# The first feed-forward product of a one-core kernel by Strassen's scheme

### What is the reference?

```python
xn   = rmsnorm(x, norm1_g)
proj = xn @ w_in                     # then a gated conv and a gated delta rule give mixed
h    = x + mixed @ w_o
f    = jnp.square(jax.nn.relu(rmsnorm(h, norm2_g) @ w_up)) @ w_down   # 1024 -> 4096 -> 1024
y    = rmsnorm(h + f, final_g)
```

### What was edited?

Rows are taken in two groups of four and five row tiles, and each group goes through all eight chunks (16 turns; the weights are loaded once for each group). In a turn the up product is cut into halves in all three dimensions, and seven products of halves, with 256 hidden columns, 512 inputs and 256 or 320 rows each, stand for eight. VectorE makes four sums of weight pieces for each turn and six sums of row pieces for each group; the sums are then split into hi and lo as before. Some products add onto others in PSUM; four partial results are kept in SBUF by ScalarE (keep), and VectorE adds the others to them (join). Relu and square are one VectorE instruction for each block of 128 hidden columns and half a group's rows. A turn's down product covers the group's row tiles and begins with k tiles 2 and 3 of two outputs. The turned rows are first copied to SBUF and split later. The last row tile is normed in two halves, and the semaphores of an earlier store are used again. Cut to its core:

```diff
+        GROUPS = ((0, 4), (4, RT))
+        HALF = tuple((b - a) * P // 2 for a, b in GROUPS)
+        FIRST = tuple(a * P for a, b in GROUPS)
+        TURNS = len(GROUPS) * NFC
+        group = lambda t: t // NFC
+        tiles_of = lambda t: GROUPS[group(t)][1] - GROUPS[group(t)][0]
+        U11, U12, US2, US1, US3, US4, U22, UD = range(8)
+        PER = 11
+        number = lambda t, j: PER * t + j
+        unit = lambda t, j: NU + number(t, j)
+        slot = lambda t, j: number(t, j) % 4
+        downs = lambda t: sum(2 * tiles_of(n) for n in range(t))
...
+        x_of = [[B[g][0][0], B[g][1][0], x_val[g][2], x_val[g][3], x_val[g][4], B[g][1][1], x_val[g][6]] for g in range(2)]
...
+        U_BANK, Z_BANK, Y_BANK = 4, 2, 0
+        PROD_BANK = (U_BANK, Z_BANK, U_BANK, Y_BANK, U_BANK, Y_BANK, U_BANK)
+        NEW = (True, True, False, True, False, False, False)
+        made = lambda t, i, m: 14 * t + 2 * i + m + 1
+        BLOCKS = [(m, 0, 1, m) for m in range(2)] + [(2 + m, 1, 4, m) for m in range(2)] + \
+                 [(m, 1, 5, m) for m in range(2)] + [(2 + m, 0, 6, m) for m in range(2)]
+        BLOCK_BANK = [Z_BANK + m for m in range(2)] + [U_BANK + m for m in range(2)] + \
+                     [Y_BANK + m for m in range(2)] + [U_BANK + m for m in range(2)]
+        KEPT = ((0, 0, 0, 0), (2, 0, 1, 4), (3, 2, 1, 2), (6, 2, 0, 6))
...
+            def weight_sum(t, n):
+                tensor = nc.vector.tensor_tensor
+                if n == 1:
+                    dve.wait_ge(raw_ready[0], 32 + 16 * (2 * t + 1))
+                    dve.wait_ge(raw_ready[1], 32 + 16 * (t + 1))
+                    ins = tensor(s1, pieces(r21), pieces(r22), ALU.add)
+                if n == 2:
+                    dve.wait_ge(raw_ready[3], 32 + 16 * (2 * t + 1))
+                    dve.wait_ge(s_made, 4 * t + 1)
+                    ins = tensor(s2, s1, pieces(r11), ALU.subtract)
+                if n == 3:
+                    dve.wait_ge(lo_done, unit(t, U11) + 1)
+                    ins = tensor(pieces(r11), pieces(r11), pieces(r21), ALU.subtract)
+                if n == 4:
+                    dve.wait_ge(lo_done, unit(t, U12) + 1)
+                    dve.wait_ge(s_made, 4 * t + 2)
+                    ins = tensor(pieces(r12), pieces(r12), s2, ALU.subtract)
+                ins.then_inc(s_made, 1)
...
+            def row_sum(g, n):
+                tensor = nc.vector.tensor_tensor
+                (b11, b12), (b21, b22) = B[g]
+                val = x_val[g]
+                if n == 1:
+                    dve.wait_ge(copied, 2 * GROUPS[g][1])
+                    ins = tensor(val[2], b22, b12, ALU.subtract)
...
+                ins.then_inc(t_made, 1)
...
+            def join(t, pair_):
+                w = HALF[group(t)]
+                for q in (2 * pair_, 2 * pair_ + 1):
+                    k, half, i, m = BLOCKS[q]
+                    val = block_at(a_val, t, k, half)
+                    dve.wait_ge(kept, 8 * t + kept_for[q])
+                    dve.wait_ge(prod, made(t, i, m))
+                    nc.vector.tensor_tensor(val, ps[:, BLOCK_BANK[q], 0:w], val, ALU.add).then_inc(joined, 1)
+            def relu_square(t, pair_):
+                for q in (2 * pair_, 2 * pair_ + 1):
+                    k, half, _, _ = BLOCKS[q]
+                    val = block_at(a_val, t, k, half)
+                    if q < 6:
+                        dve.wait_ge(joined, 6 * t + q + 1)
+                    else:
+                        dve.wait_ge(kept, 8 * t + kept_for[q])
+                    nc.vector.scalar_tensor_tensor(val, val, 0.0, val, ALU.max, ALU.mult).then_inc(relu_sq, 1)
+            def rest_hidden(t, pair_):
+                for q in (2 * pair_, 2 * pair_ + 1):
+                    k, half, _, _ = BLOCKS[q]
+                    dve.wait_ge(a_hi_done, 8 * t + q + 1)
+                    nc.vector.tensor_tensor(block_at(a_lo, t, k, half), block_at(a_val, t, k, half),
+                                            block_at(a_hi, t, k, half).bitcast(F32), ALU.subtract).then_inc(a_lo_done, 1)
...
         def scalar(act):
...
+            for t in range(TURNS):
+                if t:
+                    split(t, US2)
+                keep(t, 0)
+                if t:
+                    split(t, US1)
                 else:
+                    round_x(0, 4)
+                split(t, US3)
+                round_hidden(t, 0)
+                split(t, US4)
+                if t in (0, NFC):
+                    round_x(group(t), 5)
+                keep(t, 1)
+                if t == 0:
+                    copy_turned(7)
+                if t in (0, NFC):
+                    round_x(group(t), 6)
+                split(t, U22)
+                keep(t, 2)
+                split(t, UD)
+                round_hidden(t, 1)
+                split(t, UD + 1)
+                round_hidden(t, 2)
+                split(t, UD + 2)
+                keep(t, 3)
+                round_hidden(t, 3)
+                split(t, UD + 3)
+                if t == 0:
+                    copy_turned(8)
+                if t == NFC - 1:
+                    for i in range(4):
+                        round_x(1, i)
+                if t < TURNS - 1:
+                    split(t + 1, U11)
+                    split(t + 1, U12)
+                if t == NFC - 1:
+                    round_x(1, 4)
...
         def vector(dve):
...
+            row_sum(0, 1)
+            row_sum(0, 2)
+            weight_sum(0, 1)
+            weight_sum(0, 2)
+            rest_x(0, 0)
+            rest_x(0, 1)
+            scale(6)
+            rest_x(0, 2)
+            rest(0, U11)
+            weight_sum(0, 3)
+            rest(0, U12)
+            weight_sum(0, 4)
+            rest(0, US2)
+            rest(0, US1)
+            row_sum(0, 3)
+            add_x(7)
+            mean_of(7)
+            add_x(8)
+            scale(7)
+            row_sum(0, 4)
+            rest_x(0, 3)
+            row_sum(0, 5)
+            row_sum(0, 6)
+            rest_x(0, 4)
+            for t in range(TURNS):
+                if t:
+                    rest(t, US2)
+                    rest(t, US1)
+                else:
+                    rest(t, US3)
+                join(t, 0)
+                relu_square(t, 0)
+                if t:
+                    rest(t, US3)
+                rest_hidden(t, 0)
+                rest(t, US4)
+                if t == 0:
+                    mean_of(8)
+                if t in (0, NFC):
+                    rest_x(group(t), 5)
+                    rest_x(group(t), 6)
+                rest(t, U22)
+                if t == 0:
+                    scale(8)
+                rest(t, UD)
+                join(t, 1)
+                relu_square(t, 1)
+                rest(t, UD + 1)
+                rest_hidden(t, 1)
+                join(t, 2)
+                relu_square(t, 2)
+                rest(t, UD + 2)
+                rest_hidden(t, 2)
+                relu_square(t, 3)
+                rest(t, UD + 3)
+                rest_hidden(t, 3)
+                if t == TURNS - 1:
                     continue
+                n = tiles_of(t)
+                for i in range(2 * n):
+                    if t == NFC - 1 and i < 2:
+                        rest_x(1, i)
+                    add(t, i)
+                    if t == NFC - 2 and i >= 2 * n - 2:
+                        row_sum(1, i - (2 * n - 2) + 1)
+                    if t == NFC - 1 and i == 1:
+                        rest_x(1, 2)
+                    if i in (1, 3):
+                        weight_sum(t + 1, (i + 1) // 2)
+                    if t == NFC - 1 and i == 3:
+                        row_sum(1, 3)
+                    if i in (n, n + 1):
+                        rest(t + 1, i - n)
+                        weight_sum(t + 1, i - n + 3)
+                    if t == NFC - 1 and i == n:
+                        row_sum(1, 4)
+                    if t == NFC - 1 and i == n + 1:
+                        rest_x(1, 3)
+                    if t == NFC - 1 and i == n + 2:
+                        row_sum(1, 5)
+                        row_sum(1, 6)
+                if t == NFC - 1:
+                    rest_x(1, 4)
...
         def tensor(pe):
...
+            def product(t, i):
+                g = group(t)
+                pe.wait_ge(lo_done, unit(t, i) + 1)
+                if t in (0, NFC):
+                    pe.wait_ge(x_split, 7 * g + i + 1)
+                s, w = slot(t, i), HALF[g]
+                for m in range(2):
+                    if i == 0:
+                        if t:
+                            pe.wait_ge(kept, 8 * t - 1 + m)
+                        else:
+                            pe.wait_ge(copied, 12)
+                    if i == 1:
+                        if t:
+                            pe.wait_ge(joined, 6 * t - 5 + m)
+                            pe.wait_ge(copied, 2 * RT)
+                        else:
```

(332 more changed lines are left out.)

296 lines of the change are left out of this document (127 added, 169 removed).

### Where does the old version spend its time?

The page is one execution under the profiler, slowest core; times in us unless marked ns, Lnnn a source line. Parts: engine busy times, 40 slices in busy tenths (PEclk is TensorE's granted clock), DMA queues, the critical chain, the costliest instruction groups (busy, mean ns, idle before and its releaser), DMA issues.

```text
span 1801.0 us, 23069 instructions
## 1 busy us (share of the span) xinstructions
PE 1765.7 (98%) x10045; PEld 1666.2 (93%) x10045; DVE 723.4 (40%) x1014; ACT 419.9 (23%) x837; POOL 95.6 (5%) x101
## 2 busy tenths in 40 slices
PE   5999999999999999999999999999999999999998
PEld 5999989998999999999978989989898989899896
DVE  4576546674412323233443342333333332323334
ACT  4222224452311111111412221112030211212122
POOL 1000023433000000000000000000000000000001
PEclk9999999999999999999999999999999999999999
DMA  5011120003311111111240111111111111111102
GB/s 190 24 47 36 52 79 10 1 25 94 103 39 47 36 47 48 37 47 36 82 152 24 47 45 38 36 49 45 47 36 35 59 36 47 35 48 36 47 12 106
DMA packets 110384, 92.78 MB, mean 52 GB/s; under 512 B 4138, under 2 KB 94967, under 8 KB 110284
## 3 DMA queue, kind: packets, MB, share of 16 engines
q1 hardware_dynamic: 110284, 91.31, 16.6%
HBM read 81.66 MB, written 9.64 MB: 51 GB/s over the span
## 4 chain that ended last, share of the span: by engine, by line
PE 84%; DVE 1%; issue 0%; ACT 0%; POOL 0%; POOLq 0%; DVEq 0%; ACTq 0%
PE ps L1836 25%; PE ps L2249 22%; PE ps L2258 21%; PE ps L2231 5%; PE ps L1325 3%; PE ps L1343 2%; PE ps L1401 0%; PE ps L2240 0%; PE ps L1416 0%; PE ps L1425 0%; PE ps L1271 0%; PE ps L1353 0%; PE ps L1410 0%; PE ps L1379 0%; DVE rows L2158 0%
## 5 line engine op out<-in xcount | busy, mean ns | idle before, releaser
L2249 PE MATMUL ps<-xn_hi,w_hi 128*128 128x384 f32 x768 | 256.8, 334 | 0.0
L2249 PE MATMUL ps<-xn_hi,w_lo 128*128 128x384 f32 x768 | 256.6, 334 | 0.0
L2249 PE MATMUL ps<-xn_lo,w_hi 128*128 128x384 f32 x768 | 256.6, 334 | 0.0
L2258 PE MATMUL ps<-w_hi,hid_hi 128*128 128x512 f32 x576 | 225.0, 391 | 0.9 <-DVE rows L2158 0.2
L1836 PE MATMUL ps<-xn_hi,g_hi 128*128 128x384 f32 x672 | 225.0, 335 | 0.0
L1836 PE MATMUL ps<-xn_lo,g_hi 128*128 128x384 f32 x672 | 224.5, 334 | 0.0
L1836 PE MATMUL ps<-xn_hi,g_lo 128*128 128x384 f32 x672 | 224.5, 334 | 0.0
L2258 PE MATMUL ps<-w_hi,hid_lo 128*128 128x512 f32 x576 | 224.3, 389 | 0.0
L2258 PE MATMUL ps<-w_lo,hid_hi 128*128 128x512 f32 x576 | 224.3, 389 | 0.0
L2158 DVE TENSOR_TENSOR rows<-ps,rows 128x512 f32<-128x512 f32 x144 | 99.5, 691 | 246.6 <-PE ps L2258 246.6
L2249 PEld LDWEIGHTS ps<-xn_lo,w_hi 128*128 128x128 f32 x768 | 144.2, 188 | 0.3
(11 more groups left out here) (255 smaller groups left out, 2546.5 us busy)
## 6 DMA issues: line engine op xcount, KB each, us to landing
ff_raw<-in_w_up SPq DMA_DIRECT2D x32, 512.0 KB, 4.1
ff_raw<-in_w_down SPq DMA_DIRECT2D x32, 512.0 KB, 4.1
g_raw<-in_w_in SPq DMA_DIRECT2D x28, 512.0 KB, 3.8
w_raw<-in_w_in SPq DMA_DIRECT2D x16, 512.0 KB, 3.9
rows<-in_x_prompt SPq DMA_DIRECT2D x9, 512.0 KB, 6.1
out<-out SPq DMA_DIRECT2D x9, 512.0 KB, 2.6
wo_raw<-in_w_o SPq DMA_DIRECT2D x8, 512.0 KB, 3.7
z_gates<-z_sb SPq DMA_DIRECT2D x4, 576.0 KB, 2.8
```

Of the source, the lines that this page charges most:

```text
L2249: last = nc.tensor.matmul(ps[:, 3 * up_set(j) + g, 0:NW], y[j][:, w], x[:, k, x_at], start=(k == 0 and m == 0), stop=(k == KD - 1 and m == 2))
L2258: last = nc.tensor.matmul(ps[:, 6 + n % 2, :], x[:, k, r * P:(r + 1) * P], y[s][:, w], start=(k == 0 and m == 0), stop=(k == 3 and m == 2))
```

### How long did it take before?

| | before |
|---|---|
| time, median of 3 runs | 1803.75 us (1803.54 to 1805.83) |
| profiled execution: its own time, its span | 1803.0 us, 1801.0 us |
| granted TensorE clock, mean | 0.998 |
| TensorE (PE) busy | 1765.7 us, 98% |
| VectorE (DVE) busy | 723.4 us, 40% |
| ScalarE (ACT) busy | 419.9 us, 23% |
| HBM traffic over the span | 51 GB/s |
| chain that ended last: share of PE | 84% |

### What happened to the run time?

The kernel now needs 0.53% more time.

| | before | after |
|---|---|---|
| time, median of 6 runs | 1803.76 us (1803.33 to 1806.04) | 1814.06 us (1813.05 to 1817.69) |
| profiled execution: its own time, its span | 1803.0 us, 1801.0 us | 1817.69 us, 1815.9 us |
| granted TensorE clock, mean | 0.998 | 0.994 |

The ratio is 1.0053 (95% interval 1.0043 to 1.0064): slower by 0.5%, about 10 us. The profiled execution is the slowest of its six.

What follows compares the result with a forecast made beforehand. The prediction took TensorE as the bound in the feed-forward stage, its matmuls back to back. It summed 1803.75 - 41 + 65 + 12 - 2 to about 1838 us and predicted 1836 us, range 1800 to 1860.

Steps and rivals of the forecast that it cites:

- TensorE's own work falls by 41 us: Up matmuls: 1344 of 256 and 1344 of 320 columns replace 2304 of 384; with down matmuls 753 us against 8 x 99.35.
- The chain of joins, squares, roundings, splits and rests behind the fourth product: End of each turn, through VectorE and ScalarE: VectorE idles about 1.5 us per rounding and split, three times; TensorE waits.
- The waits are 4.3 us a turn in group one, 3.8 us in group two, 65 us in all: After TensorE's products and 5.5 us of down work in hand (group one); sixteen turns add 65 us.
- 10 to 15 us once, before the first turn and between the groups: Row sums and splits there, done by VectorE in line with additions TensorE waits for, cost another 10 to 15 us.
- The split last row gives back about 2 us: Splitting the last row was claimed to give back about 2 us of the total.
- The strongest way to be faster: Chains fit under the products and first down matmuls, leaving a few microseconds of waits: about 1775 us; chance of faster 0.17.

### Why was the prediction wrong in size and right in direction?

The prediction was 1836 us, 1800 to 1860, with 0.78 for slower. The kernel is slower, by 10 us where 32 were forecast.

The main cause of the measured outcome: Strassen's scheme shortens TensorE's own work, and waits at the head of the down products give all of it back. With only six ScalarE instructions of a turn put in another order, the hidden blocks' roundings behind the weight splits, and all work kept, the kernel took 1762.3 us instead of 1814.1, TensorE's waits in the down products fell from 41.8 to 2.0 us, and VectorE's busy time stayed at 991 us. In that kernel one steady turn of the first row group (four row tiles) and one of the second (five) together take 93.80 us, where a chunk of before took 99.35: 44 us saved in eight. In the changed kernel the same two turns are 2.9 and 2.8 us longer: 46 us lost in sixteen. So the saving is lost to the order in which ScalarE serves VectorE, not to the amount of work that the change puts on VectorE; with the weight sums on VectorE nearly all left out the kernel still took 1809.7 us. The some 10 us on top are what comes once: the first turn, the turn between the row groups, and stretches at half clock behind long waits.

Step by step:

- *TensorE's own work falls by 41 us, at 118 to 120 ns and 147 ns a matmul.* Right: 120 and 147 ns, and steady up products of 20.15 and 24.63 us, together 8 x 44.78 = 358 us against 8 x 49.95 = 400. The Trainium skill, "TensorE: Matmul & The Clock Gate", section "Back-to-back issue gap", gives columns / 2.4 + 2.5 ns as the gap of an isolated matmul, an estimate of 109 and 136 ns; the trace does not agree for these matmuls, and the measurement decides. The line through the two widths of the profile before was the better guide.
- *The chain of joins, squares, roundings, splits and rests behind the fourth product makes TensorE wait in each turn.* Right, and in the very order named: VectorE idles 1.42 us for each rounding and split. Four fifths of these waits end with the addition to the rows, the others with the rest of a hidden block.
- *The waits are 4.3 us a turn in group one, 3.8 us in group two, 65 us in all.* This term failed. The waits lengthen a steady turn by 2.9 and 2.8 us, 46 us in sixteen; the records show them as 2.4 and 2.3 us, 41.8 us in all. With 46 in place of 65 the sum would have come to some 1819 us: this step is 19 of the 24 us by which the sum, 1838, was too long. The chain was summed from mean durations, 0.42 us for a block of 256 columns and 1.22 us for a weight rest, laid end to end. In the trace a pair of such blocks takes 0.67 us from its start to the next pair's, 0.33 us a block, and a block starts 1.14 us after a weight rest: VectorE begins an instruction some 0.09 us before the record of the one before it ends. Over the some sixteen blocks of the chain that is 1.4 us, and the down product went on after both waits 28.5 us into the turn where 29.9 was reckoned; this is read from the timeline. The Trainium skill, "Perfetto Trace Analysis", section "Optimizing Scalar/DVE Operations", says of the access overhead of an instruction, about 60 ns for VectorE on SBUF, that the profiled latency holds about twice as much, since the write-acknowledgement half overlaps with the next instruction; the trace agrees that records overlap, by 0.09 us here.
- *10 to 15 us once, before the first turn and between the groups.* About right. The first turn took 5.7 us more than a steady one (the first chunk of before 3.1 us more), the turn between the groups 6.9 us more, of which 3.7 us went away when the weight sums were cut. Stretches of half clock behind the long waits, some 1.6 us each and four in the profiled execution, were not reckoned with.
- *The split last row gives back about 2 us.* 1.1 us: from the last matmul's start to the end it takes 6.5 us for 7.6.
- *The strongest way to be faster: the chains fit under the products.* It did not happen, but the reordered kernel shows that it can: with the roundings behind the splits it took 1762 us, 13 us below the 1775 named.

So the direction was right with some luck. The sum had the steady turns 24 us slower (65 - 41); they came out even, 796.3 us for 794.8, and that the kernel is slower at all hangs on what comes once.

The reordering gained more than the waits on record: 54 us from one profiled execution to the other, where the waits fell by 40. The turns show why. Waits recorded as 0.7 and 1.7 us make a turn of group one 2.9 us longer, since a matmul of 512 columns is recorded with 0.39 us but the next one starts after 0.23 us, so that each wait is recorded 0.16 us too short, and since the matmuls right behind a wait start further apart. Three stretches at half clock less make some 5 us of the rest. What stays open is what decides whether the clock falls behind a wait.

### What carries over to other kernels?

When an engine that is 55% busy holds up one that is 96% busy, look at the order in which a third one (here ScalarE) serves it. Put what has its input already (here the weight splits) ahead of what must first wait (here the roundings). A saving in matmuls shortens the time in which everything else has to hide, so reckon the chain behind the last matmul together with the saving. Sum such chains by the distance from start to start in the timeline, not by mean durations.

### What did the runs show of the hardware?

A wait can cost more than its length. When ScalarE was made to copy two weight pieces of each turn twice, TensorE stood still for 1.7 and 2.6 us, with 12 matmuls between, and the records show it at half clock (1.2 GHz for 2.4) soon after it went on; its timeline there:

```profile
1078.25 0.47 PE L2632 MATMUL ps<-w_hi,hid_hi 128*128 128x512 f32 x1 [2.61 <-DVE rows L2400]
1078.56 0.39 PE L2632 MATMUL ps<-w_hi,hid_lo 128*128 128x512 f32 x1
...
1079.69 0.63 PE L2632 MATMUL ps<-w_lo,hid_hi 128*128 128x512 f32 x1
1080.12 0.63 PE L2632 MATMUL ps<-w_hi,hid_hi 128*128 128x512 f32 x1
```

Matmuls start 0.43 us apart for a while instead of 0.23 us. In the changed kernel, with 0.7 and 1.7 us in the same places, no steady turn of group one showed it. The one turn of the kernel with the doubled copies that escaped took 46.76 us where its neighbours took 48.3 and 48.4. So 28 us of added waits cost 47.5 us from one profiled execution to the other. That the clock fell because of the waits is read from where it fell; no run held the waits and changed the rest. Nor does the same wait always bring it: the last turn's long wait, 2.5 us, was followed by half clock in the changed kernel and not in the one with the weight sums cut.
